# Memory keys and values as three products of rounded parts, with the low parts formed by GpSimd

### What does this kernel compute?

```python
def mem_attention(xq, mem_n, w_mem_kv):
    B_, S, _ = xq.shape
    M = mem_n.shape[1]
    mk, mv = jnp.split(mem_n @ w_mem_kv, 2, axis=-1)
    ...
    p = jax.nn.softmax(jnp.einsum('bshd,bmhd->bhsm', qh, mk), axis=-1)
    o = jnp.einsum('bhsm,bmhd->bshd', p, mv)

def first_block(x, mem, ...):
    mem_n = rmsnorm(mem, mem_norm_g)
    for i in range(DEPTH):
        ...
            h = even_layer(h, mem_n, norm_g[i], ..., ev_w_mem_kv[j], ev_w_out[j])
        ...
            h = odd_layer(h, mem_n, norm_g[i], ..., od_w_mem_kv[j], od_w_out[j], rel_bias)
```

### What was edited?

- The four blocks of the memory become a `SplitProjection` of eight pieces (0 and 1 `mk_e`, 2 and 3 `mv_e`, 4 and 5 `mk_o`, 6 and 7 `mv_o`) with the same buffers and waits as the later ones; the class takes its source for each block, its moving operand and its number of row tiles as arguments. `Projection` and its ring slots go.
- The turned memory is kept as two parts, high and low (`m_parts`). ACT writes the high part as it wrote `memT`; DVE forms the low part from PSUM (`vector_out_low`, eight instructions of 128 x 256).
- The low part of each weight piece is formed by GpSimd (`pool_split`), not by DVE: eight subtractions of 128 x 2048.
- ACT's eight rounding copies are put between its other steps: 0 ahead of the turned memory, 1 behind it, 2 ahead of the sums of `norm_x`, 3 behind its root, 4 to 7 around the copies of `mv_e`, then the first piece of `ahead`.
- The turns of `C` stand between the pieces 4 and 5, in the banks 6, 7, 4 and 5. PE waits for DVE to have taken them ahead of piece 6. Ahead of the second piece of each block PE waits until the banks of the block before are emptied.

```diff
 class SplitProjection:
-    def __init__(self, k, name, table, src, on_act=(), after=None, flip=0, by_tile=False):
+    def __init__(self, k, name, table, src, on_act=(), after=None, flip=0, by_tile=False, u=None, tiles=NT):
...
+    def pool_split(self, pool, n):
+        pool.wait_ge(self.high, n + 1)
+        pool.tensor_tensor(self.part(n, 1), self.raw(n), self.part(n, 0).bitcast(F32), ALU.subtract
+                           ).then_inc(self.low, 1)
...
+    def vector_out_low(self, dve):
+        for kk in range(KD):
+            dve.wait_ge(self.ready, (kk | 1) + 1)
+            dve.scalar_tensor_tensor(out=self.uT[:, 1, kk, :], in0=self.turned_to(kk), scalar=self.gT[:, kk:kk + 1],
+                                     in1=self.uT[:, 0, kk, :].bitcast(F32), op0=ALU.mult, op1=ALU.subtract
+                                     ).then_inc(self.low, 1)
...
 def mem_in(k):
-    kv = Projection(k, "mem_kv", MEM_KV_E + MEM_KV_O, 0, MT, ("mv_e", "mv_o"), memT, N_MEM)
+    kv = SplitProjection(k, "mem_kv", MEM_KV_E + MEM_KV_O, [d["ev_w_mem_kv"][0]] * 2 + [d["od_w_mem_kv"][0]] * 2,
+                         ("mv_e", "mv_o"), flip=1, u=k.m_parts, tiles=MT)
+    C_BANKS = (6, 7, 4, 5)
...
-            load_weights(k, sp, "mem_in", 2)
+            for n in range(2):
+                kv.begin(sp, n)
...
-            load_weights(k, sp, "mem_in", 3)
-            sp.wait_ge(k.chunk_used, 1)
-            for n in range(2):
-                ahead.begin(sp, n)
-            load_weights(k, sp, "mem_in")
-
+            kv.sync(sp, 2)
+            ahead.sync(sp, 0, 2)
...
+            pe.wait_ge(norm_m.low, KD)
+
+            def guest(block, bank):
+                if block == 2:
                     pe.wait_ge(pp.c_in, 16 * 10)
                     for c in range(4):
                         for t4 in range(4):
-                            t = pe.transpose(k.ps[:, (7, 0, 1, 2)[c], P * t4:P * (t4 + 1)],
+                            t = pe.transpose(k.ps[:, C_BANKS[c], P * t4:P * (t4 + 1)],
...
+            def left(block):
+                if block == 0:
+                    pe.wait_ge(t_out, 2)
+                if block == 2:
                     pe.wait_ge(pp.c_out, 4)
 
-            kv.tensor(pe, between)
+            kv.tensor(pe, guest, left)
...
             act.wait_ge(gain_loaded, 16)
+            kv.scalar_split(act, 0)
             norm_m.scalar_out(act)
+            kv.scalar_split(act, 1)
...
+            kv.scalar_split(act, 2)
             norm_x.scalar_sums(act, x_loaded)
             norm_x.scalar_root(act)
...
+            kv.scalar_split(act, 3)
...
+            kv.scalar_split(act, 4)
+            empty("mv_e")
+            for n in range(5, 8):
+                kv.scalar_split(act, n)
+            ahead.scalar_split(act, 0)
+            empty("mv_o")
...
             dve.wait_ge(pp.taken, 1)
+            norm_m.vector_out_low(dve)
             dve.wait_ge(pp.dt_ok, 1)
...
+        @block.gpsimd
+        def _(pool):
+            for n in range(len(kv.table)):
+                kv.pool_split(pool, n)
```

More of the change, by code:

```diff
@@ L248, in slot @@
     def slot(self, n):
-        return RING + (1 if n == 3 else (n + (n >= 4)) % NRING) * SLOT
+        return RING + (n + 2) % NRING * SLOT
 def weight_chunks(k):
@@ L321, in wait_chunk @@
     eng.wait_ge(k.w_loaded[n % NRING], 16 * (n // NRING + 1))
-class Group:
-    def __init__(self, i, n, what, col, width, turned, t, last, done, evac, place):
-        self.i, self.n, self.what, self.col, self.width, self.turned, self.t = i, n, what, col, width, turned, t
-        self.last, self.done, self.evac, self.place = last, done, evac, place
-        self.bank = i % 8
-def plan(table, first, row_tiles, on_act):
-    groups, done, place = [], 0, {"act": 0, "dve": 0}
-    base_col = {}
-    for c, (what, lo, n, turned) in enumerate(table):
-        base_col.setdefault(what, lo)
-        tiles = n // P if turned else row_tiles
-        for t in range(tiles):
-            last = t == tiles - 1
-            done += 0 if last else 1
-            eng = "act" if what in on_act else "dve"
-            place[eng] += 1
-            groups.append(Group(len(groups), first + c, what, lo - base_col[what], n, turned, t, last, done, eng,
-                                place[eng]))
-    return groups
@@ L351 @@
-class Projection:
-    def __init__(self, k, name, table, first, row_tiles, on_act, uT, n_tok):
-        self.k, self.uT, self.n_tok = k, uT, n_tok
-        self.groups = plan(table, first, row_tiles, on_act)
-        self.group_done = k.sem(name + "_group_done")
-        self.emptied = {"act": k.sem(name + "_emptied_by_act"), "dve": k.sem(name + "_emptied_by_dve")}
-    def tensor(self, pe, between=None):
-        k = self.k
-        for g in self.groups:
-            if between:
-                between(g.i)
-            if g.t == 0:
-                wait_chunk(k, pe, g.n)
-            if g.i >= 8:
-                old = self.groups[g.i - 8]
-                pe.wait_ge(self.emptied[old.evac], old.place)
-            w = view(k, k.slot(g.n), KD, g.width)
-            for kk in range(KD):
-                if g.turned:
-                    mm = pe.matmul(k.ps[:, g.bank, 0:self.n_tok], w[:, kk, g.t * P:(g.t + 1) * P],
-                                   self.uT[:, kk, :], start=kk == 0, stop=kk == KD - 1)
-                else:
-                    mm = pe.matmul(k.ps[:, g.bank, 0:g.width], self.uT[:, kk, g.t * P:(g.t + 1) * P],
-                                   w[:, kk, :], start=kk == 0, stop=kk == KD - 1)
-            mm.then_inc(k.chunk_used if g.last else self.group_done, 1)
-    def wait_group(self, eng, g):
-        if g.last:
-            eng.wait_ge(self.k.chunk_used, g.n + 1)
-        else:
-            eng.wait_ge(self.group_done, g.done)
@@ L414, in __init__ @@
             ends = n % self.parts == self.parts - 1
-            for t in range(w // P if turned else NT):
+            for t in range(w // P if turned else tiles):
                 place[eng] += 1 if ends else 0
@@ L484, in tensor @@
                 in_bank[g.bank] = g
-            out = k.ps[:, g.bank, 0:S if g.turned else g.width]
-            w, u = [self.part(g.n, i) for i in range(2)], k.u_parts
+            out = k.ps[:, g.bank, 0:self.tokens if g.turned else g.width]
+            w, u = [self.part(g.n, i) for i in range(2)], self.u
             for kk in range(HALF):
@@ L945, in _ @@
             dve.memset(table[NBUCKET:NBUCKET + 1, :], -BIG).then_inc(masked, 1)
-            mine = [g for g in kv.groups if g.evac == "dve"]
+            mine = [g for g in kv.groups if g.evac == "dve" and g.ends]
             r = {n: pp.prm[:, i, :] for i, n in enumerate(
@@ L1027, in _ @@
             ahead.vector_split(dve, 0)
+        @block.gpsimd
+        def _(pool):
+            for n in range(len(kv.table)):
+                kv.pool_split(pool, n)
+    ahead.after = None
 def even_in(k):
```

49 lines of the change are left out of this document (20 added, 29 removed).

### Where does the old version spend its time?

How to read it: one execution, slowest core, us unless ns; L and a number is a source line. 1 busy time by engine, 2 the same in 40 slices (tenths; PEclk the granted TensorE clock), 3 DMA queues, 4 the chain that set the end, 5 groups by cost and what they waited for, 6 DMA issues and landing times. The chain is left out here.

```text
span 2354.1 us, 32376 instructions
## 1 busy us (share of the span) xinstructions
PE 2219.4 (94%) x13808; PEld 1644.3 (70%) x13808; DVE 816.8 (35%) x1655; ACT 504.3 (21%) x885; POOL 209.4 (9%) x172
## 2 busy tenths in 40 slices
PE   8999999999999998999989999999999999999984
PEld 5889888888888777878877775555555555555552
DVE  6553255243225687454266461111111111111112
ACT  3222333231223554242214220000000000000001
POOL 0540000011100000750000000000000000000000
PEclk9999999999999999999999999999999999999997
DMA  8343222244321101435163789999999999999996
GB/s 258 144 132 128 72 84 90 99 165 156 116 90 28 41 24 48 160 117 166 58 128 126 282 328 409 427 427 427 426 427 427 427 427 426 427 427 427 426 426 247
DMA packets 122932, 569.18 MB, mean 242 GB/s; under 512 B 30595, under 2 KB 44535, under 8 KB 96887
## 3 DMA queue, kind: packets, MB, share of 16 engines
q1 hardware_dynamic: 110468, 533.21, 57.8%
q0 software_dynamic: 11168, 29.68, 3.7%
q10 hardware_dynamic: 1152, 4.19, 0.5%
HBM read 543.63 MB, written 35.80 MB: 246 GB/s over the span
## 5 line engine op out<-in xcount | busy, mean ns | idle before, releaser
L496 PE MATMUL ps<-w_parts,u_parts 128*128 128x512 f32 (+2 forms) x1920 | 414.7, 376 | 2.9 <-DVE u_parts L684 2.6
L496 PEld LDWEIGHTS ps<-w_parts,u_parts 128*128 128x128 f32 x1920 | 349.5, 188 | 61.3 <-DVE u_parts L684 3.1
L3166 PE MATMUL ps<-mem,mem_u 128*64 128x256 f32 x2464 | 289.7, 389 | 2.5 <-DMA mem<-in_expert_w_up 2.5
L461 DVE TENSOR_TENSOR w_parts<-w_raw,w_parts 128x2048 fp32r<-128x2048 f32 (+2 forms) x70 | 161.9, 2313 | 322.4 <-ACT w_parts L456 322.2
L3281 DVE TENSOR_TENSOR mem_c<-mem_c,ps 128x256 f32<-128x256 f32 x64 | 26.9, 421 | 694.3 <-PE ps L3166 694.3
L3166 PEld LDWEIGHTS ps<-mem,mem_u 128*64 128x64 f32 x2464 | 179.1, 134 | 108.5 <-issue 15.0
L3193 PE MATMUL ps<-mem,mem_c 128*64 128x512 f32 x624 | 198.9, 632 | 23.0 <-DMA mem<-in_expert_w_down 13.8
L456 ACT CAST w_parts<-w_raw 128x2048 fp32r<-128x2048 f32 (+2 forms) x70 | 128.6, 1837 | 398.9 <-PE ps L496 166.2
L1535 PE MATMUL ps<-w_parts,u_parts 128*128 128x512 f32 x768 | 181.6, 393 | 0.4 <-DVE u_parts L1564 0.4
L1535 PEld LDWEIGHTS ps<-w_parts,u_parts 128*128 128x128 f32 x768 | 142.3, 188 | 29.7 <-issue 0.8
L494 PE MATMUL ps<-u_parts,w_parts 128*128 128x512 f32 x672 | 154.5, 390 | 1.7 <-DVE w_parts L461 1.7
(11 more groups left out here) (432 smaller groups left out, 2653.1 us busy)
## 6 DMA issues: line engine op xcount, KB each, us to landing
mem<-in_expert_w_gate SPq DMA_DIRECT2D x39, 2048.0 KB, 36.1
mem<-in_expert_w_up SPq DMA_DIRECT2D x38, 2048.0 KB, 42.2
mem<-in_expert_w_down SPq DMA_DIRECT2D x37, 2048.0 KB, 42.3
mem_u<-in_expert_w_up SPq DMA_DIRECT2D x26, 2048.0 KB, 40.3
mem_u<-in_expert_w_down SPq DMA_DIRECT2D x19, 2048.0 KB, 43.1
mem_c<-in_expert_w_gate SPq DMA_DIRECT2D x13, 2048.0 KB, 35.9
mem_u<-in_expert_w_gate SPq DMA_DIRECT2D x12, 2048.0 KB, 37.6
w_raw<-in_od_w_in SPq DMA_DIRECT2D x21, 1024.0 KB, 5.1
```

The lines of the kernel that those rows point to most:

```text
L461: dve.tensor_tensor(self.part(n, 1), self.raw(n), self.part(n, 0).bitcast(F32), ALU.subtract).then_inc(self.low, 1)
L496: mm = pe.matmul(out, u[:, x, ku, g.t * P:(g.t + 1) * P], w[y][:, kk, :], start=first, stop=last)
L3166: mm = pe.matmul(ps[SLOTS * h:SLOTS * (h + 1), bank, 0:256].rearrange("s (c j) -> s c j", j=2), x[:, kk, :], w[:, kk, :].rearrange("p (c h ...
```

### What were the times without the change?

| | us |
|---|---|
| median of 3 runs | 2351.59 |
| lowest and highest of them | 2350.28, 2352.26 |
| the profiled execution | 2356.14 |
| span of the profiled execution, first to last instruction | 2354.1 |

### What happened to the run time?

The edit cost 1.4% of the run time.

The changed kernel takes **2384.23 us** (median of 4 runs, 2383.95 to 2386.56) against 2351.93 us for the kernel before in the same session (4 runs, 2350.28 to 2354.63): a ratio of **1.0136, 95% interval 1.0124 to 1.0149**. It is slower by 32.3 us; against the 2353.6 to 2353.9 us that 8 to 19 later runs of the kernel before gave it is 30 to 31. The forecast was 2377.9, with a range of 2363 to 2392. In the profiled executions the span went from 2354.1 to 2384.7 us, +30.6.

A forecast was written before the change was run, and what follows sets the result against it. PE alone bounded the memory stage; three products save it 11.2 us, but GpSimd's subtractions delay DVE's last table by 29.6, moving the stage's end +26.3: 2356.14 becomes 2382.4, less 4.55 to the median gives 2377.9 us, range 2363 to 2392.

The forecast's parts named there:

- The price of GpSimd's subtraction: Memory stage: each 128 x 2048 subtraction on GpSimd takes 4.6 us, lower end 3.9, upper end 7.7.
- rival C: Memory stage: writing the rounded type makes GpSimd's subtractions slow, 7.7 us each; +46 us, 2398 us; chance 0.08.
- Whole instructions exclude one another: GpSimd and DVE instructions with both inputs in SBUF never overlap; each subtraction falling on DVE's memory-stage chain costs it 4.6 us.
- Rival A: Memory stage, 26 to 98 us: DVE's short instructions slip past GpSimd; +2.3 us, 2353.9, up to +8 with cold restarts; chance 0.10.
- D: Memory stage: fewer subtractions meet DVE, because late pieces fall behind the tables; +8 to +14 us, about 2362; chance 0.04.
- The new end: Memory stage: piece 7 waits for DVE's odd-key copies until 98.9 us; the stage ends at 107.7 against 81.4, +26.3 us.
- Later stages should last as before: Stages behind the memory stage's barrier: they start later but keep their lengths, so nothing is added there.
- Rival B: Memory stage: PE stays the bound and the stage ends at 73.5 us; -7.9 us, 2343.7 us; chance 0.04.

The follow-up runs named there:

- the first padded kernel: The kernel before with 96 unread 32x32 turns more on PE ahead of the memory's turns, first set of runs: 2365.60 us, ratio 1.0053; profiled execution 2356.91.
- the narrow subtractions: The changed kernel with GpSimd's eight subtractions cut from 128x2048 to 128x32, the rest of the low parts left zero: 2360.28 us, ratio 1.0032.
- the rebuilt version: Against the changed kernel: low parts on DVE, key copies, read-out and norm's scaling on ACT, loads and waits reordered, 32 unread PE turns: 2350.38 us, ratio 0.9986.

### Why was the prediction right, and where it was not?

**The price of GpSimd's subtraction: right.** Six of the eight subtractions took 4.52 to 4.60 us, against 4.6 from the slope of the earlier trace rows. The other two, for the pieces 3 and 4, took 4.85 and 5.00: they were issued under a scaling of DVE and had to wait 0.4 to 0.6 us for its end, so the exclusion holds in the other direction too. That the rounded type would make GpSimd slow (rival C) is out.

**Whole instructions exclude one another: right, and it carried the forecast.** The six instructions that were caught on the chain lost 4.21, 4.30, 4.37, 4.40, 4.41 and 4.18 us, 25.9 together; the sines came 1.95 us late, against +2.0. I had charged 4.6 for each, that is 27.6; in all six the DVE instruction began 0.04 to 0.51 us into the subtraction, so that it lost less than a whole one. That, and a wait of 0.5 us ahead of the last even key copy that fell away, is why the last table ended at 95.19, not 97.4. Rival A, short instructions that slip past, is out: 32 and even four columns are held. So is D, late pieces behind the tables: the last subtraction ended at 78.23, 17 us ahead of the last table.

**What is held.** I had treated scalings and copies inside SBUF like two-input instructions, with no row to show it. They are: L880 (4.68 us for two scalings of 32 columns), L483 (7.04 against 2.74) and L971 (a copy). Here the trace agrees with the Trainium skill, "SBUF — State Buffer", section Who interferes with whom, by which `copy` and `tensor_scalar` can take the shared ports too. What reads PSUM is not held: the eight L531 took 3.23 us, 0.40 each, wholly beside a GpSimd subtraction.

**The new end: right in kind.** Piece 7 waits for DVE's copies behind the tables, as written, and takes 8.41 us against 8.1. Around the two waits of PE ahead of pieces 6 and 7 the granted clock fell to the 1.2 GHz level (stretch, length, busy time of PE and weight loads, DVE, ACT, POOL, granted clock, DMA):

```profile
80.00:85.00 5.00, 1.28 (x3) 1.09 (x4) 4.79 (x11) 0.00 (x0) 0.00 (x0) 0.50 0.48 162
85.00:92.00 7.00, 6.98 (x22) 5.12 (x21) 6.75 (x7) 0.00 (x0) 0.00 (x0) 0.71 0.08 33
95.00:100.00 5.00, 2.99 (x7) 2.44 (x8) 3.28 (x6) 0.00 (x0) 0.00 (x0) 0.58 1.02 425
```

ACT's last copy, which the sum had at 107.7, ended at 106.06, and the turn stands at 106.42: +24.7 against +26.3, almost wholly the 27.6 that should have been 25.9.

**A wait in the wrong place.** I expected 7 us of idle time ahead of piece 3. There are 9.29 ahead of piece 2 and 2.84 ahead of piece 3. I followed DVE and did not follow SP: piece 2's load stands behind the loads of the read-out, is issued at 27.87 us, and ACT's rounding waits 7.88 us for it, until 33.61. It cost nothing, since DVE's chain is later still.

**"Later stages should last as before": wrong.** This is the term that failed, 6.7 us at the state-space stage, and it is most of why 2384 was measured and not 2378. In the profiled executions the memory stage gave 1.6 us less than forecast, the way to the state-space stage 0.5 more, that stage 6.7 more and the stages behind it 1.3 less: +30.6 in place of +26.3. The other 2 us are the step from the profiled execution to the median, 4.55 us in before and 2.33 in after. That the range held the time is luck as far as this term goes: it had left room for other errors, a dearer GpSimd and a slower piece 7. I counted the 96 more products by their time in the stage where they run, and not as a shift of PE's later instructions. Eleven profiles show that the idle time moves with the number of products ahead of it and comes back after 128. Of the five with 96 products more, four lose 6.1 to 7.5 us against the 26.0 of before, and one 2.1. The first half of the theory, that a place in the stream decides, is shown. That PE waits there for a block of instructions rests on the packet of the instruction queue that ends 1.4 to 1.9 us before PE goes on, in all eleven, and on the number of these packets: 112 of 16 KB in before for 13808 products, one for some 123. No row names the engine that a packet is for. The Trainium skill, "Runtime: NRT & Kernel Launch", section Instruction fetch mechanics, says that instructions are refilled in blocks of 16 KiB, 256 instructions, and that crossing an edge is "mostly hidden". The period of 128 products with their weight loads agrees with the first; of the second the runs show 0.4 to 6.2 us that are not hidden. Why an edge at the 198th product costs little and one at the 230th much is open. With the edge at the 196th to 198th product the packet began 5.7 to 6.4 us behind the first product, at the 228th to 230th 8.8 to 12.1, and no row says when it was asked for.

The idle time is also more than its own length. Behind the 4.84 us in after the granted clock is at the 1.2 GHz level for most of 5 us; behind the 1.49 us in before it stays at 1.00, and so it does behind the 3.52 us of the first padded kernel. The stretch during the idle time and the one behind it, after and then before:

```profile
1229.70:1234.60 4.90, 0.06 (x4) 0.04 (x2) 4.65 (x5) 0.00 (x0) 0.00 (x0) 0.78 1.26 109
1234.60:1239.60 5.00, 5.00 (x37) 4.28 (x38) 4.93 (x3) 0.59 (x1) 0.00 (x0) 0.53 1.28 108
```

```profile
1201.50:1203.00 1.50, 0.04 (x2) 0.04 (x2) 1.47 (x2) 0.00 (x0) 0.00 (x0) 1.00 1.28 106
1203.00:1208.00 5.00, 4.00 (x68) 3.63 (x68) 4.75 (x5) 0.69 (x2) 0.00 (x0) 1.00 1.27 110
```

**Rival B.** The -7.9 us of a PE that stays the bound would not have come even with a free GpSimd: with the narrow subtractions the turn stood at 81.03, since DVE's tables are the next bound. It took the rebuilt version, with DVE relieved, to reach 74.77.

### What carries over to other kernels?

Work given to GpSimd beside a DVE that is busy with SBUF operands is paid by DVE at GpSimd's price: 4.2 to 4.4 us for each of these subtractions, where DVE itself would have taken 2.29. Before PE's chain is shortened, look at which engine ends next and with how much slack: DVE had 13 us, took back all but 0.7 us of PE's gain even unhindered, and had to be relieved first. And when a change adds matmuls, expect a later stage of short matmuls to move against the edges of PE's instruction blocks: compare "issue" rows stage by stage, and try a few dozen idle instructions ahead, before explaining a loss there by the change itself.

### What did the runs show that I had not expected?

- PE can stand still for 0.4 to 6.2 us inside a run of short products where it waits for no semaphore, at a place that depends on how many instructions stand ahead, and 32 turns that nobody reads took 4 to 6 us off the changed kernel.
- The eight bias products took 7.00 us in before and 3.76 in after, with nothing changed in them. The column of the granted clock shows 1.00 over the 7.00 us and 0.94 over the 3.76, but the 1.00 stands for a want of records: the trace of before has its first clock record at 26.34 us, that of after at 13.92. The two go together in all eleven traces: 7.00 us in the five whose records begin at 25.5 to 27.6 us, 3.7 to 4.1 in the six whose records begin at 13.2 to 17.4. So the 7.00 us fit products that still ran at the 1.2 GHz level; no record of the clock shows it directly. This moves the start of the projection by some 3 us from execution to execution.
- One tensor subtracted from itself took GpSimd 3.7 us for 128x2048 where two different ones took 4.5 to 4.6.
